# Second-layer output products as three products of halves, and earlier weight splits, in a two-layer decoder on eight cores

## The chip, the cores and the metric

The kernel runs on the 8 cores of one Trainium2 chip. The cores do not exchange data: each computes its own 128 rows of the result. The metric is the device time in microseconds (us) of the slowest core. A measurement of this kernel can tell a change from none at about 0.5%. The engines of a core are PE (TensorE, matrix products; PEld is its weight load), DVE (VectorE), ACT (ScalarE), POOL (GpSimd) and SP (SyncE, which issues all DMAs here). Each engine works through its own list of instructions in order and waits at semaphores.

## The reference, cut to what matters

```python
for layer in range(DEPTH):                      # two layers, SEQ = D_MODEL = 1024
    if layer < N_A_LAYERS:                      # layer A: differential causal attention, 8 heads
        shift, scale, gate = ada_modulation(c, a_ada_w[l], a_ada_b[l], 3)
        u = rms_norm(h, a_norm_g[l]) * (1 + scale) + shift
        q, k, v, z = jnp.split(u @ a_w_in[l], 4, axis=-1)
        q, k = rms_norm(q per sub-head), rms_norm(k per sub-head)
        o = diff_causal_attention(q, k, v, lam, slopes_a)
        o = rms_norm(o, a_subln_g[l]) * (1.0 - lambda_init)
        h = h + gate * ((o * jax.nn.silu(z)) @ a_w_out[l])
        k_s, v_s = keys and values made once from h for layer B
    else:                                       # layer B: sliding-window attention, 16 heads
        u = rms_norm(h, b_norm_g[l]) * (1 + scale) + shift
        q, z = jnp.split(u @ b_w_in[l], 2, axis=-1)
        o = sliding_window_sink_attention(rms_norm(q), k_s, v_s, b_sinks[l], slopes_b)
        h = h + gate * ((o * jax.nn.silu(z)) @ b_w_out[l])   # the output products of the title
```

Everything is float32.

## The kernel before

**Layer A** runs in units, one per head: unit u projects queries, keys, values and gates of head u for 8 row tiles (`project(u, i)`, i = 0 to 7), and in between the attention of head h = u - 1 is done (scores, exponentials, weights turned, weighed sums). The order of every engine's work is written out by hand; there is no scheduler.

**Products of halves.** A float32 weight chunk (128 x 512) lands in one of four `raw` buffers. ACT rounds it to a high half (`w_hi`, `split_high`, line 1012), and DVE or POOL subtracts to get the low half (`w_lo`, `split_low`, line 436). PE then makes three products, high by high, high by low and low by high (`three`, lines 613 to 615). A unit has eight such chunks; they are called c0 to c7 below, and chunk cj of unit u + 1 is number 8(u + 1) + j in the program. Before, POOL splits the even chunks c0, c2, c4, c6 and DVE the odd ones. `raw` has four buffers, so c4 to c7 are loaded only when c0 to c3 have been split; the list of loads (SP) also holds the modulation blocks (`load_ada`), which DVE multiplies and sums in `later_modulation` (line 1452).

**The boundary between two units.** At the end of unit u PE turns the first keys of head u (`turn_keys(2u)`, line 652, four transposes). ACT and DVE halve them (`keys_high`, `keys_low`), DVE splits chunks, takes masked maxima of the scores (`masked_max`, line 1534), and normalizes the second group of keys (`group_sums`, line 1482, and `group_norm`). PE meanwhile does `project(u, 7)`, the scores of the new head and `project(u + 1, 0)`, chunk by chunk, and then turns the second group of keys, `turn_keys(2u + 1)`. After that it runs on to the next `turn_keys`.

**After the last unit** come the output products of layer A (`out_a`), whose last six of the split chunks are read from `raw_out`, the gates' rows, and the norm of h (`row_squares` to `row_normed`), which PE turns in `turn_rows`.

**Layer B**: queries (`project_b`, a plain float32 product), keys and values, gates z (`project_gates`, products of halves since their chunks are split by `gates_high` on ACT and `gates_low` on DVE), attention in four groups (`b_scores`, `b_masked_max`, `b_exps`, `b_turn`, `b_weigh`, `b_out`), and the output products `out_products(part, halves)`: part 0 has four row chunks, parts 1 and 2 two each, for two halves of the columns. They are plain float32 products of `obT` (line 869); the profile has two records for each such product of 128 x 512.

Of the kernel before, what the change touches and what calls it, by code (L numbers as in the profile page):

```python
# [15 lines left out]
F32 = mybir.dt.float32  # L16
# [91 lines left out]
def build(nc, x_rows, par, par_rows, dist_a, dist_b, ada_w, w_all, w_b, w_kv, out):  # L108
    ctx = ExitStack()
    with ctx:  # L110
# [89 lines left out]
        def late(name, shape, dt=F32):  # L200
# [19 lines left out]
        obT = over(bias_at, "obT", [P, KD, P])  # L220
        ukv = over(e_at, "ukv", [P, KD, 2 * P])
# [20 lines left out]
                    + [wb_ring[:, s:s + RING + 1:RING, :] for s in [(8 * U_BQ + i) % RING for i in range(KD + 2)]])  # L242
# [54 lines left out]
        ub_high, ub_low = sem("ub_high"), sem("ub_low")  # L297
# [88 lines left out]
        def wb_pair(m):  # L386
            if m < KD:
                return wb_pairs[m]
            return bz_raw[m - KD] if m < 2 * KD else wb_pairs[m - KD]
# [52 lines left out]
        def _(sp):  # L442
# [8 lines left out]
            def load_wb(m):  # L451
# [9 lines left out]
                elif m < KD + 4:  # L461
                    for i in range(2):
                        slot_free(sp, 8 * U_BQ + 2 * (m - KD) + 2 + i)
                elif m < 2 * KD:
                    sp.wait_ge(*((wb_used, 4), (bq_mm, 1), (wb_used, KD + 3), (bq_mm, 2))[m - KD - 4])
                else:
                    c = m - 2 * KD
                    sp.wait_ge(*((wb_used, 2 * (KD - 1) + c + 1) if c < KD - 1 else (bz_mm, 1)))
# [38 lines left out]
            for u in range(1, A_HEADS):  # L507
# [10 lines left out]
                else:  # L518
                    for i in range(2, ADA_UNIT - 1):
                        load_ada(u, i)  # L520
                    load_w(k + 4)
                    load_ada(u, ADA_UNIT - 1)
                    load_w(k + 5)
                    if u + 1 < A_HEADS:
                        load_ada(u + 1, 0)
                    load_w(k + 6)
# [25 lines left out]
        def _(pool):  # L552
# [29 lines left out]
            for u in range(1, A_HEADS):  # L582
# [26 lines left out]
        def _(pe):  # L609
# [227 lines left out]
            out_a(0, 1, range(5, 6))  # L837
# [4 lines left out]
            out_a(0, 1, range(6, h))  # L842
# [4 lines left out]
            out_a(1, 1, range(0, 4))  # L847
# [23 lines left out]

            def project_gates(bank, half, chunks=range(KD)):
                for c in chunks:
                    p, s = (KD * half + c) // 2, c % 2
                    pe.wait_ge(w_low[p % 2], bz_count(p))
                    pe.matmul(ps[:, bank, :], ub_hi[:, c, :], bz_high[p][:, s, :], start=(c == 0), stop=False)
                    pe.matmul(ps[:, bank, :], ub_hi[:, c, :], bz_low[p][:, s, :], start=False, stop=False)
                    mm = pe.matmul(ps[:, bank, :], ub_lo[:, c, :], bz_high[p][:, s, :], start=False, stop=(c == KD - 1))
                    mm.then_inc(wb_used if c < KD - 1 else bz_mm, 1)
# [9 lines left out]
            out_a(1, 1, range(4, h))  # L889
# [27 lines left out]
            project_gates(0, 0)  # L917
# [4 lines left out]
            mm.then_inc(b_turned, 1)  # L922
            S_BANK = (4, 6)
# [84 lines left out]
        def _(act):  # L1008
# [223 lines left out]
            for u in range(2, A_HEADS):  # L1232
# [8 lines left out]
                out_high(h - 1)  # L1241
                exps(h, 0)
                copy_out(u, 1)
                copy_out(u, 2)
# [6 lines left out]
                roots(2 * u)  # L1251
                copy_out(u, 4)
                weights_out(h, 1)
                split_high(k + 8)
# [3 lines left out]
                split_high(k + 9)  # L1258
                out_roots(h)
                split_high(k + 10)  # L1260
# [10 lines left out]
            for j in range(8, 10):  # L1271
                split_high(k + j)
            keys_high(2 * h + 1)
            split_high(k + 10)
            out_high(h - 1)
# [115 lines left out]
            def gates_high(p):  # L1391
                wb_arrived(act, KD + p)
                act.activation(bz_high[p], bz_raw[p], ACT.Copy).then_inc(w_high[p % 2], 1)
# [4 lines left out]
            act.activation(flat(ub_hi[:, :, :]), flat(ub[:, :, :]), ACT.Copy).then_inc(ub_high, 1)  # L1398
# [22 lines left out]
            b_gate_in(0)  # L1421
            b_exps(0)
            b_weights_out(0)
            b_exps(1)
            b_weights_out(1)
            b_sinks(0)
            b_gate(0)
            b_exps(2)
            b_weights_out(2)
# [5 lines left out]
            ob_turn_out(1)  # L1435
# [3 lines left out]
        def _(dve):  # L1439
# [260 lines left out]
            for u in range(2, A_HEADS):  # L1700
# [33 lines left out]
                later_modulation(u, 7)  # L1734
# [4 lines left out]
            split_low(dve, k + 5)  # L1739
# [6 lines left out]
            keys_low(2 * h + 1)  # L1746
            split_low(dve, k + 9)
            out_low(h - 1)
# [154 lines left out]
            def gates_low(p):  # L1903
                dve.wait_ge(w_high[p % 2], bz_count(p))
                dve.tensor_tensor(bz_low[p], bz_raw[p], bz_high[p].bitcast(F32), ALU.subtract).then_inc(w_low[p % 2], 1)
# [8 lines left out]
            dve.wait_ge(ub_high, 1)  # L1914
# [9 lines left out]
            dve.tensor_copy(gcol[:, :, :], mod[:, M_B_GATE:M_B_GATE + KD].unsqueeze(2).to_broadcast([P, KD, P])).then_inc(gate_cols, 1)  # L1924
# [4 lines left out]
            b_sink_logits(0)  # L1929
            b_masked_max(2)  # L1930
            b_masked_max(3)
            b_sink_logits(1)
            b_out(0)
            b_clamp(1)

            dve.wait_ge(ob_turned, 1)
# [91 lines left out]
```

## Time and profile before

| what | value |
|---|---|
| median of 3 runs | 457.62 us (456.47 to 458.34) |
| the profiled execution | 457.1 us |
| its span on the slowest core (core 0) | 454.1 us |
| spans of the eight cores | 449.0 to 454.1 us |
| PE matmul busy | 429.1 us (94%) |
| DVE busy | 351.1 us (77%) |
| ACT busy | 264.3 us (58%) |
| POOL busy | 78.6 us (17%) |
| matmuls of `three` idle for a low half from DVE, whole span | 3.1 us |

The span is the time from the first to the last instruction of a core; the execution's own time is 3.0 us longer than the longest span. Busy shares are averages over stages with different limits. In a timeline the columns are start, duration, engine, line, operation, output and inputs, shapes, count, and in brackets the idle time just before and what ended it.

### The profile page before, as it was taken

The numbers are of one execution on the slowest core, as the hardware profiler recorded it, in microseconds if no ns is written. First come the engines' busy times: TensorE is split into PE (matmuls) and PEld (weight loads), VectorE is DVE, ScalarE is ACT, GpSimd is POOL, SyncE is SP. The second block draws the span as 40 slices with busy tenths as digits, with TensorE's granted clock in tenths as the row PEclk, the third lists the DMA queues.
The fourth block names the chain that finished last, engine by engine and source line by source line (L and its number), as shares of the span: only waits on it lengthen the run. The fifth ranks groups of instructions, "written<-read, shape, count | busy, mean of one in ns | idle before, by whom it ended". The sixth has DMA issues, their size and how long they took to land.

```text
span 454.1 us, 7666 instructions; the slowest of 8 cores (449.0 to 454.1 us)
## 1 busy us (share of the span) xinstructions
PE 429.1 (94%) x2728; PEld 370.6 (82%) x2728; DVE 351.1 (77%) x753; ACT 264.3 (58%) x614; POOL 78.6 (17%) x80
## 2 busy tenths in 40 slices
PE   5799899999999999999999999998999899998996
PEld 3788788998899799789969978996998686486862
DVE  1579995878997988989798898979868766587542
ACT  5777766665465474646547454654745847574730
POOL 0000042020023103303210330321033360000110
PEclk9999999999999999999999999999999899999999
DMA  8999982154435743752765376367406947719201
GB/s 200 314 321 340 315 232 61 25 137 113 147 94 162 209 154 105 188 205 94 169 205 157 99 201 193 94 167 205 140 24 156 316 166 211 287 58 276 95 0 46
DMA packets 28261, 75.85 MB, mean 167 GB/s; under 512 B 3008, under 2 KB 3264, under 8 KB 27968
## 3 DMA queue, kind: packets, MB, share of 16 engines
q1 hardware_dynamic: 28224, 75.37, 56.0%
q8 instruction: 21, 0.34, 0.3%
q14 instruction: 16, 0.13, 0.1%
HBM read 74.84 MB, written 0.52 MB: 166 GB/s over the span
## 4 chain that ended last, share of the span: by engine, by line
PE 68%; DVE 19%; ACT 5%; DMA 3%; issue 3%; SPq 1%; DVEq 0%; ACTq 0%
PE ps L613 12%; PE ps L615 12%; PE ps L614 12%; PE ps L869 6%; PE ps L686 6%; DVE w_lo L436 5%; DMA ada<-ada_w 3%; PE ps L667 3%; PE ps L677 3%; PE ps L668 3%; DVE adabuf L1452 2%; DVE ada L1452 2%; DVE e L1534 2%; PE ps L955 2%; PE ps L883 2%
## 5 line engine op out<-in xcount | busy, mean ns | idle before, releaser
L613 PE MATMUL ps<-w_hi,u_hi 128*128 128x256 f32 (+1 forms) x512 | 163.6, 320 | 5.3 <-DVE w_lo L436 3.1
L615 PE MATMUL ps<-w_hi,u_lo 128*128 128x256 f32 (+1 forms) x512 | 158.8, 310 | 0.0
L614 PE MATMUL ps<-w_lo,u_hi 128*128 128x256 f32 (+1 forms) x512 | 158.7, 310 | 0.0
L613 PEld LDWEIGHTS ps<-w_hi,u_hi 128*128 128x128 f32 x512 | 97.6, 191 | 14.9 <-DVE w_lo L436 6.1
L614 PEld LDWEIGHTS ps<-w_lo,u_hi 128*128 128x128 f32 x512 | 97.6, 191 | 5.6 <-issue 0.5
L615 PEld LDWEIGHTS ps<-w_hi,u_lo 128*128 128x128 f32 x512 | 97.4, 190 | 5.4
L1452 DVE CUSTOM_DVE_ANT_0 adabuf<-adabuf,c_silu,prm 128x1024 f32<-128x1024 f32 x52 | 82.0, 1579 | 0.0
L1064 ACT ACTIVATE e<-e,negm 128x1024 f32<-128x1024 f32 (+1 forms) x31 | 33.8, 1093 | 27.2 <-DVE negm L1534 27.2
L1012 ACT ACTIVATE w_hi<-raw 128x512 fp32r<-128x512 f32 x68 | 40.9, 622 | 14.7 <-DMA raw<-w_all 14.5
L436 POOL TENSOR_TENSOR w_lo<-raw,w_hi 128x512 fp32r<-128x512 f32 x27 | 37.8, 1401 | 62.3 <-ACT w_hi L1012 62.3
L1030 ACT ACTIVATE st<-ps 128x256 f32<-128x256 f32 x64 | 24.2, 387 | 29.7 <-PE ps L615 29.4
L436 DVE TENSOR_TENSOR w_lo<-raw,w_hi 128x512 fp32r<-128x512 f32 x41 | 35.9, 883 | 0.6 <-ACT w_hi L1012 0.3
L667 PE MATMUL ps<-kk,qst 128*128 128x512 f32 (+1 forms) x64 | 26.2, 410 | 2.4 <-issue 1.9
L686 PE MATMUL ps<-st,aT 128*128 128x128 f32 x226 | 27.7, 275 | 0.0
L686 PEld LDWEIGHTS ps<-st,aT 128*128 128x128 f32 x226 | 26.6, 192 | 0.2 <-ACT aT L1073 0.2
L668 PE MATMUL ps<-kk,qst 128*128 128x512 f32 (+1 forms) x64 | 25.0, 390 | 0.0
L1534 DVE CUSTOM_DVE_ANT_0 e<-ps,bias,negm 128x512 f32<-128x512 f32 x31 | 22.1, 748 | 2.9 <-PE ps L668 2.6
L1534 DVE CUSTOM_DVE_ANT_0 e<-ps,bias 128x512 f32<-128x512 f32 (+1 forms) x31 | 18.8, 625 | 4.6 <-PE ps L668 3.2
L1510 DVE TENSOR_TENSOR kk<-ps,kk 64x512 fp32r<-64x512 f32 x16 | 10.9, 684 | 14.2 <-ACT kk L1057 14.1
L566 POOL TENSOR_SCALAR ez<-ez 128x256 f32<-128x256 f32 x8 | 3.4, 426 | 99.0 <-ACT st L1030 99.0
L1551 DVE SCALAR_TENSOR_TENSOR e<-e,ratio 128x1024 f32<-128x1024 f32 (+1 forms) x15 | 19.3, 1289 | 0.5
L737 PE MATMUL ps<-x_diag,x_row 128*128 128x128 f32 x128 | 15.8, 280 | 3.7 <-DVE x_diag L1586 2.8
(254 smaller groups left out, 729.7 us busy)
## 6 DMA issues: line engine op xcount, KB each, us to landing
adabuf<-ada_w SPq DMA_DIRECT2D x52, 512.0 KB, 4.7
raw<-w_all SPq DMA_DIRECT2D x68, 256.0 KB, 4.4
wb_ring<-w_b SPq DMA_DIRECT2D x15, 512.0 KB, 11.3
ada<-ada_w SPq DMA_DIRECT2D x12, 512.0 KB, 13.5
x_row<-x_rows SPq DMA_DIRECT2D x8, 512.0 KB, 10.4
raw_out<-w_all SPq DMA_DIRECT2D x4, 512.0 KB, 7.9
raw<-w_b SPq DMA_DIRECT2D x3, 512.0 KB, 12.2
wb_u<-w_b SPq DMA_DIRECT2D x3, 512.0 KB, 16.7
```

What stands on the lines that cost most here:

```text
L436: eng.tensor_tensor(w_lo[:, w_slot(k), :], raw_chunk(k), w_hi[:, w_slot(k), :].bitcast(F32), ALU.subtract).then_inc(w_low[k % 2], 1)
L613: pe.matmul(o, s_hi, w_hi[:, s, t], start=start, stop=False)
L614: pe.matmul(o, s_hi, w_lo[:, s, t], start=False, stop=False)
L615: return pe.matmul(o, s_lo, w_hi[:, s, t], start=False, stop=stop)
L667: pe.matmul(o, qst[:, 0, 2 * t + s, :], kk[:, s, lo:hi], start=True, stop=False)
L668: mm = pe.matmul(o, qst[:, 1, 2 * t + s, :], kk[:, s, lo:hi], start=False, stop=True)
L686: mm = pe.matmul(weighed_out(h, t), turned_weights(h, t)[:, j * P:(j + 1) * P], st[:, V0 + NT * (h % 2) + j, :], start=(j == t), stop=(j = ...
L869: mm = pe.matmul(ps[:, bank, :], rows[:, c, :], wb_chunk(n), start=(c == 0), stop=(c == KD - 1))
L1012: act.activation(w_hi[:, w_slot(k), :], raw_chunk(k), ACT.Copy).then_inc(w_high[k % 2], 1)
L1064: act.activation(e, e, ACT.Exp, scale=-1.0, bias=negm[:, t, s:s + 1], accum_out=lsum[:, t, s:s + 1]).then_inc(exped, 1)
L1452: dve.tensor_tensor_reduce(weights, weights, c_silu[:, :], 1.0, prm[:, C_ADAB + j:C_ADAB + j + 1], ALU.mult, ALU.add, mod[:, j:j + 1]).the ...
L1534: dve.tensor_tensor_reduce(e, ps[:, score_bank(h, t, c) + s, lo - FW * c:hi - FW * c], bias[:, t, lo:hi], -1.0, negm[:, t, 2 + s:3 + s] if ...
```

## The change

1. In layer B the output products of parts 0 and 1 (six of eight row chunks) become products of halves, as the gates' are. The weight pairs are loaded into the buffers of the gates, split there in place by `gates_high(8)` to `(13)` on ACT and `gates_low(8)` to `(13)` on DVE, and the turned rows are halved on DVE (`ob_halves`). Part 2 stays a plain product. The copy of the second gate rows (`gtab`) goes from DVE to ACT.
2. In the units of layer A, c0 to c3 and c5 and c7 are now split by DVE, and POOL keeps c4 and c6. c0, c1 and c2 are split in the middle of the unit before; c5 follows c3 at the unit's end; the last modulation of a unit goes behind the first masked maxima of the next, and c7's split goes ahead of `group_sums`. The loads are reordered to match.
3. At the end of layer A, ACT halves the last keys before it splits the `raw_out` chunks, and two heads of `out_a(·, 1, ·)` stand earlier on PE. In layer B the last two chunks of the first gates' half stand behind the turning of the queries and keys.

```diff
             for u in range(2, A_HEADS):          # DVE
                 for s in range(2):
                     masked_max(h, 0, 0, s)
                 if u > 2:
-                    split_low(dve, k + 5)
+                    later_modulation(h, 7)
+                    split_low(dve, k + 7)
                     group_sums(2 * h + 1)
-                    split_low(dve, k + 7)
                     group_norm(2 * h + 1)
...
+                dve.wait_ge(w_low[0], 4 * u + 4)
+                split_low(dve, k + 8)
                 later_modulation(u, 3)
...
+                split_low(dve, k + 9)
                 later_modulation(u, 4)
...
+                split_low(dve, k + 10)
                 later_modulation(u, 6)
                 queries_low(u)
-                split_low(dve, k + 9)
...
                 split_low(dve, k + 11)
-                later_modulation(u, 7)
+                split_low(dve, k + 13)
...
-                    pool.wait_ge(w_low[0], 4 * (u + 1))
-                    for k in range(8 * (u + 1), 8 * (u + 2), 2):
+                    pool.wait_ge(w_low[0], 4 * u + 6)
+                    for k in range(8 * (u + 1) + 4, 8 * (u + 2), 2):
                         split_low(pool, k)
...
             split_high(k + 7)                    # ACT, after the last unit
-            for j in range(8, 10):
+            keys_high(2 * h + 1)
+            out_high(h - 1)
+            for j in range(8, 11):
                 split_high(k + j)
-            keys_high(2 * h + 1)
-            split_high(k + 10)
-            out_high(h - 1)
...
-            out_a(0, 1, range(5, 6))             # PE, after the last unit
+            out_a(0, 1, range(5, h))
             turn_last_out(0)
             pe.wait_ge(gate_cols, 1)
             pe.wait_ge(a_copied, 2 * A_HEADS)
             gate_as_rows(range(KD)).then_inc(gate_rows, 1)
-            out_a(0, 1, range(6, h))
...
-            out_a(1, 1, range(0, 4))
+            out_a(1, 1, range(0, 5))
...
+            def three_b(bank, hi, lo, c, n):
+                p, s = n // 2, n % 2
+                pe.wait_ge(w_low[p % 2], bz_count(p))
+                pe.matmul(ps[:, bank, :], hi[:, c, :], bz_high[p % KD][:, s, :], start=(c == 0), stop=False)
+                pe.matmul(ps[:, bank, :], hi[:, c, :], bz_low[p % KD][:, s, :], start=False, stop=False)
+                return pe.matmul(ps[:, bank, :], lo[:, c, :], bz_high[p % KD][:, s, :], start=False, stop=(c == KD - 1))
...
                 for half in halves:
-                    project_b(6 + half, U_OUT_B, obT, yb_mm, b_chunks(part), lambda c: out_b_place(half, c))
+                    if part < 2:
+                        for c in b_chunks(part):
+                            three_b(6 + half, obT_hi, obT_lo, c, 2 * KD + out_b_place(half, c))
+                    else:
+                        project_b(6 + half, U_OUT_B, obT, yb_mm, b_chunks(part), lambda c: out_b_place(half, c))
...
+            def ob_halves(part):                 # DVE, layer B
+                c = b_chunks(part)
+                rows, turned = slice(c[0], c[-1] + 1), groups(turned_out(part), P)
+                dve.wait_ge(ob_turned, part + 1)
+                dve.tensor_copy(obT_hi[:, rows, :], turned).then_inc(rows_high, 1)
+                dve.wait_ge(rows_high, part + 2)
+                dve.tensor_tensor(obT_lo[:, rows, :], turned, obT_hi[:, rows, :].bitcast(F32), ALU.subtract).then_inc(ob_copied, 1)
+
+            ob_halves(0)
             b_out(1)
+            gates_low(12)
+            ob_halves(1)
+            gates_low(13)
             b_out(2)
```

**DVE at a unit's boundary.** The first list is DVE's order before at the boundary between the fifth and the sixth unit: the low keys (kk), c3 (the first w_lo), the last modulation (adabuf), two masked maxima (e), c5, the sums, c7.

```order
L1510 TENSOR_TENSOR kk<-ps,kk 64x512 [waits k_high]
L1511 TENSOR_TENSOR kk<-ps,kk 64x512
L436 TENSOR_TENSOR w_lo<-raw,w_hi 128x512 [waits w_high_odd]
L1452 ISA adabuf,mod<-adabuf,c_silu,prm 128x1024 [waits ada_loaded1]
L1534 ISA e,negm<-ps,bias 128x512 [waits a_turned,halved,scored]
L1534 ISA e,negm<-ps,bias 128x512 [waits combined,halved,scored]
L436 TENSOR_TENSOR w_lo<-raw,w_hi 128x512 [waits w_high_odd]
L1482 TENSOR_REDUCE n_ssum<-sq 128x8 [waits n_sq]
L1484 TENSOR_SCALAR n_var<-n_ssum 128x8 [waits n_sum]
L436 TENSOR_TENSOR w_lo<-raw,w_hi 128x512 [waits w_high_odd]
L1443 TENSOR_TENSOR n_ysq<-n_y 128x8 [waits n_seed]
```

The same place in the changed kernel (its lines are numbered higher):

```order
L1528 TENSOR_TENSOR kk<-ps,kk 64x512 [waits k_high]
L1529 TENSOR_TENSOR kk<-ps,kk 64x512
L440 TENSOR_TENSOR w_lo<-raw,w_hi 128x512 [waits w_high_odd] x2
L1552 ISA e,negm<-ps,bias 128x512 [waits a_turned,halved,scored]
L1552 ISA e,negm<-ps,bias 128x512 [waits combined,halved,scored]
L1470 ISA adabuf,mod<-adabuf,c_silu,prm 128x1024 [waits ada_loaded1]
L440 TENSOR_TENSOR w_lo<-raw,w_hi 128x512 [waits w_high_odd]
L1500 TENSOR_REDUCE n_ssum<-sq 128x8 [waits n_sq]
L1502 TENSOR_SCALAR n_var<-n_ssum 128x8 [waits n_sum]
L1461 TENSOR_TENSOR n_ysq<-n_y 128x8 [waits n_seed]
```

c3 and c5 now stand together, the modulation has gone behind the maxima, and all three splits stand ahead of the sums; before, c7 stood behind them. Between c3 and the sums there were a modulation, two maxima and one split; now there are those and two splits.

**ACT after the last unit.** Before, ACT has the high keys (kk) behind two splits of `raw_out`:

```order
L1012 ACTIVATE w_hi<-raw 128x512 [waits w_used,w_loaded3]
L1012 ACTIVATE w_hi<-raw_out 128x512 [waits w_used,w_loaded0] x2
L1056 ACTIVATE kk<-ps 64x512 [waits scored,k_turned]
L1057 ACTIVATE kk<-ps 64x512
L1012 ACTIVATE w_hi<-raw_out 128x512 [waits proj,w_loaded1]
L1103 ACTIVATE oT_hi<-ps,prm 128x256 [waits o_s_turned]
```

And now, at the same place:

```order
L1068 ACTIVATE kk<-ps 64x512 [waits scored,k_turned]
L1069 ACTIVATE kk<-ps 64x512
L1115 ACTIVATE oT_hi<-ps,prm 128x256 [waits o_s_turned]
L1024 ACTIVATE w_hi<-raw_out 128x512 [waits w_used,w_loaded0] x2
L1024 ACTIVATE w_hi<-raw_out 128x512 [waits proj,w_loaded1]
```

The keys no longer stand behind instructions that wait for the DMA of `raw_out`.

**DVE near the end of layer B.** Before, from the clamp of the second gates (ez_b) on: the copy of part 0's turned rows, then `b_out(1)` and `b_out(2)` one after the other.

```order
L1901 TENSOR_SCALAR ez_b<-ez_b 128x512 [waits bz_exp]
L1937 COPY obT<-ps 128x512 [waits ob_turned]
L1887 TENSOR_TENSOR b_lsum<-b_lsum,b_esnk 128x4 [waits b_exped,b_sink_exped]
L1889 RECIPROCAL b_rl<-b_lsum 128x4 [waits b_denominator]
L1892 TENSOR_TENSOR ob_b<-ps,b_rl 128x256 [waits b_weighed,b_inverse]
L1896 TENSOR_TENSOR ob_b<-ob_b,z_b 128x256 [waits bz_gated,ob_half]
```

In the changed kernel:

```order
L1921 TENSOR_SCALAR ez_b<-ez_b 128x512 [waits bz_exp]
L1926 TENSOR_TENSOR w_lo<-wb_ring,w_hi 128x1024 [waits w_high_odd]
L1965 CAST obT_hi<-ps 128x512 [waits ob_turned]
L1967 TENSOR_TENSOR obT_lo<-ps,obT_hi 128x512 [waits rows_high]
L1907 TENSOR_TENSOR b_lsum<-b_lsum,b_esnk 128x4 [waits b_exped,b_sink_exped]
...
L1916 TENSOR_TENSOR ob_b<-ob_b,z_b 128x256 [waits bz_gated,ob_half]
L1926 TENSOR_TENSOR raw_r<-raw,raw_r 128x2x512 [waits w_high_even]
L1965 CAST obT_hi<-ps 128x256 [waits ob_turned]
L1967 TENSOR_TENSOR obT_lo<-ps,obT_hi 128x256 [waits rows_high]
L1926 TENSOR_TENSOR wb_u_r<-wb_u,wb_u_r 128x2x512 [waits w_high_odd]
L1907 TENSOR_TENSOR b_lsum<-b_lsum,b_esnk 128x4 [waits b_exped,b_sink_exped]
```

A split of a weight pair and the two halves of the turned rows stand where one copy stood, and `b_out(2)`, which begins with the last row, now stands behind an instruction that waits for PE's second turning of outputs.

## Rows read from the trace of the kernel before

**Rows 1.** Chain of waits, core 0, boundary of units: start, duration, engine, tile, line.
```profile
231.85 0.66 PE ps L652 x4
```

**Rows 2.** DVE timeline, core 0, the same boundary.
```profile
223.72 1.63 DVE L436 TENSOR_TENSOR w_lo<-raw,w_hi 128x512 fp32r<-128x512 f32 x1
225.28 1.27 DVE L1452 CUSTOM_DVE_ANT_0 adabuf<-adabuf,c_silu,prm 128x1024 f32<-128x1024 f32 x1
...
226.59 0.69 DVE L1534 CUSTOM_DVE_ANT_0 e<-ps,bias 128x512 f32<-128x512 f32 x1
...
227.82 1.36 DVE L436 TENSOR_TENSOR w_lo<-raw,w_hi 128x512 fp32r<-128x512 f32 x1
229.10 0.67 DVE L1482 TENSOR_REDUCE n_ssum<-sq 128x8 f32<-128x512 f32 x1
...
229.89 0.68 DVE L436 TENSOR_TENSOR w_lo<-raw,w_hi 128x512 fp32r<-128x512 f32 x1
```

**Rows 3.** PE timeline, core 0, the turnings of keys of units 2, 4, 5, 7.
```profile
141.74 0.60 PE L652 MATMUL ps<-ident,st 128*128 128x128 f32 x4
...
220.43 0.60 PE L652 MATMUL ps<-ident,st 128*128 128x128 f32 x4
...
260.40 0.60 PE L652 MATMUL ps<-ident,st 128*128 128x128 f32 x4
...
340.37 0.60 PE L652 MATMUL ps<-ident,st 128*128 128x128 f32 x4
350.27 0.60 PE L652 MATMUL ps<-ident,st 128*128 128x128 f32 x4
```

**Rows 4.** POOL timeline, core 0, early in the program and at the boundary.
```profile
63.13 1.74 POOL L436 TENSOR_TENSOR w_lo<-raw,w_hi 128x512 fp32r<-128x512 f32 x1
...
223.52 1.29 POOL L436 TENSOR_TENSOR w_lo<-raw,w_hi 128x512 fp32r<-128x512 f32 x1 [1.25 <-ACT w_hi L1012]
```

**Rows 5.** DVE timeline, core 0, early in the program: two splits in a row.
```profile
61.94 3.48 DVE L436 TENSOR_TENSOR w_lo<-raw_early,w_hi 128x512 fp32r<-128x512 f32 x2
```

**Rows 6.** ACT timeline, core 0: c7 at an earlier boundary, and the raw_out chunks.
```profile
149.65 0.63 ACT L1012 ACTIVATE w_hi<-raw 128x512 fp32r<-128x512 f32 x1 [0.70 <-DMA raw<-w_all]
...
351.97 1.15 ACT L1012 ACTIVATE w_hi<-raw_out 128x512 fp32r<-128x512 f32 x2 [2.67 <-DMA raw_out<-w_all]
```

**Rows 7.** PE timeline, core 0, end of layer A.
```profile
355.74 0.47 PE L667 MATMUL ps<-kk,qst 128*128 128x512 f32 x1 [1.91 <-issue]
...
369.78 0.33 PE L701 MATMUL ps<-ident,ob 128*128 128x128 f32 x1 [0.71 <-DVE ob L1778]
...
378.29 1.09 PE L860 MATMUL ps<-ident,h_hat 128*128 128x128 f32 x8 [0.91 <-ACT h_hat L1309]
```

**Rows 8.** One stretch, core 0: busy times, then granted clock, DMA share, GB/s.
```profile
356.50:359.80 3.30, 3.30 (x10) 2.51 (x9) 3.13 (x9) 2.24 (x4) 1.41 (x1) 0.52 0.99 313
```

**Rows 9.** PE timeline, core 0, layer B: gates in halves, then plain output products.
```profile
408.59 0.39 PE L876 MATMUL ps<-w_hi,ub_hi 128*128 128x512 f32 x1
...
409.27 0.39 PE L876 MATMUL ps<-w_hi,ub_hi 128*128 128x512 f32 x1
...
434.14 3.60 PE L869 MATMUL ps<-wb_ring,obT 128*128 128x512 f32 x8
437.57 1.89 PE L955 MATMUL ps<-v_b,eT_b 128*128 128x64 f32 x16
```

**Rows 10.** DVE timeline, core 0, layer B: a pair split, a row product.
```profile
410.11 1.22 DVE L1905 TENSOR_TENSOR late_r<-late_f,late_r 128x1024 fp32r<-128x1024 f32 x1
...
435.95 0.42 DVE L1892 TENSOR_TENSOR ob_b<-ps,b_rl 128x256 f32<-128x256 f32 x1
```

**Rows 11.** Spans of the cores.
```profile
core 6: 453.1 us, clock 0.991
```

**Rows 12.** PE timeline, core 6: the unit-2 turning of keys, and the late scores.
```profile
142.85 0.60 PE L652 MATMUL ps<-ident,st 128*128 128x128 f32 x4
...
355.58 0.47 PE L667 MATMUL ps<-kk,qst 128*128 128x512 f32 x1 [1.78 <-issue]
```

More of the change, by code:

```diff
@@ L220, in build @@
         obT = over(bias_at, "obT", [P, KD, P])
+        obT_hi = over(bias_at, "obT_hi", [P, KD, P], F32R)
+        obT_lo = over(bias_at + 4 * KB, "obT_lo", [P, KD, P], F32R)
         ukv = over(e_at, "ukv", [P, KD, 2 * P])
@@ L241, in build @@
                     + [over(at, f"wb_late{n}", [P, 2, FW])[:, :, :] for n, at in enumerate((kk_at + 4 * KB, st_at + 9 * KB))]
-                    + [wb_ring[:, s:s + RING + 1:RING, :] for s in [(8 * U_BQ + i) % RING for i in range(KD + 2)]])
+                    + [wb_ring[:, s:s + RING + 1:RING, :] for s in [(8 * U_BQ + i) % RING for i in range(2)]])
         raw_r = over(raw_at, "raw_r", [P, RAW, FW], F32R)
@@ L388, in wb_pair @@
                 return wb_pairs[m]
-            return bz_raw[m - KD] if m < 2 * KD else wb_pairs[m - KD]
+            if m < 3 * KD - 2:
+                return bz_raw[m % KD]
+            return late_f[:, :, (m % 2) * FW:(m % 2 + 1) * FW]
         def wb_chunk(n):
@@ L518, in _ @@
                 else:
-                    for i in range(2, ADA_UNIT - 1):
+                    for i in range(2, ADA_UNIT - 2):
                         load_ada(u, i)
                     load_w(k + 4)
+                    load_ada(u, ADA_UNIT - 2)
+                    load_w(k + 5)
+                    load_w(k + 6)
                     load_ada(u, ADA_UNIT - 1)
-                    load_w(k + 5)
                     if u + 1 < A_HEADS:
                         load_ada(u + 1, 0)
-                    load_w(k + 6)
                     load_w(k + 7)
@@ L870, in project_b @@
                     mm.then_inc(wb_used if c < KD - 1 else done, 1)
+            def three_b(bank, hi, lo, c, n):
[4 more added lines that the diff above has]
+                return pe.matmul(ps[:, bank, :], lo[:, c, :], bz_high[p % KD][:, s, :], start=False, stop=(c == KD - 1))
             def project_gates(bank, half, chunks=range(KD)):
                 for c in chunks:
[L874 to L879, printed above, removed]
+                    three_b(bank, ub_hi, ub_lo, c, KD * half + c).then_inc(wb_used if c < KD - 1 else bz_mm, 1)
             def keys_values(t):
@@ L888, in _ @@
             turn_last_out(1)
-            out_a(1, 1, range(4, h))
+            out_a(1, 1, range(5, h))
             pe.wait_ge(o_split, A_HEADS + 1)
@@ L916, in _ @@
             pe.wait_ge(ub_low, 1)
-            project_gates(0, 0)
+            project_gates(0, 0, range(6))
             turn_b_queries(1)
@@ L922, in _ @@
             mm.then_inc(b_turned, 1)
+            project_gates(0, 0, range(6, KD))
             S_BANK = (4, 6)
@@ L1241, in _ @@
                 out_high(h - 1)
+                split_high(k + 8)
                 exps(h, 0)
                 copy_out(u, 1)
+                split_high(k + 9)
                 copy_out(u, 2)
@@ L1392, in gates_high @@
                 wb_arrived(act, KD + p)
-                act.activation(bz_high[p], bz_raw[p], ACT.Copy).then_inc(w_high[p % 2], 1)
+                act.activation(bz_high[p % KD], bz_raw[p % KD], ACT.Copy).then_inc(w_high[p % 2], 1)
             b_squares(0)
@@ L1397, in _ @@
             act.wait_ge(h_turned, 4)
-            act.activation(flat(ub_hi[:, :, :]), flat(ub[:, :, :]), ACT.Copy).then_inc(ub_high, 1)
+            act.activation(flat(ub_hi[:, :, :]), flat(ub[:, :, :]), ACT.Copy).then_inc(rows_high, 1)
             gates_high(0)
@@ L1421, in _ @@
             b_gate_in(0)
+            gates_high(8)
+            gates_high(9)
             b_exps(0)
@@ L1424, in _ @@
             b_exps(1)
+            gates_high(10)
             b_weights_out(1)
@@ L1428, in _ @@
             b_exps(2)
+            gates_high(11)
             b_weights_out(2)
@@ L1434, in _ @@
             b_weights_out(3)
-            ob_turn_out(1)
+            gates_high(12)
+            gates_high(13)
+            act.wait_ge(gate_rows, 2)
+            act.activation(gtab[:, 1, :], flat(ps[:, B_TURN:B_TURN + 2, :]), ACT.Copy).then_inc(gate_done, 1)
             ob_turn_out(2)
@@ L1738, in _ @@
                 masked_max(h, 0, 0, s)
-            split_low(dve, k + 5)
             group_sums(2 * h + 1)
@@ L1929, in _ @@
             b_sink_logits(0)
+            dve.tensor_copy(gcol[:, :, :], mod[:, M_B_GATE:M_B_GATE + KD].unsqueeze(2).to_broadcast([P, KD, P])).then_inc(gate_cols, 1)
+            gates_low(8)
             b_masked_max(2)
+            gates_low(9)
+            gates_low(10)
             b_masked_max(3)
```

23 lines of the change are left out of this document (9 added, 14 removed).

## The prediction

> **What bounds the kernel now.** I read the spans first, then the chain of waits of core 0, then the timelines of the engines around the places that the change touches. Times are core 0's unless another core is named.
>
> PE is busy 94% of the span, so a change pays only where PE waits or where it has fewer products to make. The chain of waits shows one kind of place per unit where PE isn't the bound: it starts `turn_keys(2u + 1)` at 231.85 [rows 1] only when the normalized keys are there. Call X the start of `turn_keys(2u)` in the same boundary, here 220.43 [rows 3]. The stretch from X to the second turning is then 11.42 us long. From the second turning to the next X (260.40 [rows 3]) PE works without a long wait: 28.55 us. Five boundaries are changed in full, between X = 141.74 and X = 340.37 [rows 3]: 198.63 us, less five times 28.55, leaves 55.88, or 11.18 us for a mean boundary.
>
> The timeline of DVE shows of what the 11.42 consist [rows 2]: the split of c3 (223.72, it lasts 1.63), the last modulation (225.28), two maxima (226.59 to 227.82, so 1.23), the split of c5 (1.36), the sums (229.10). From the sums to the second turning it is 2.75, and the split of c7 lies inside that, in the time in which ACT makes the roots. A split alone takes 0.68 (c7's, 229.89 [rows 2]). c3's took 1.63 because POOL had begun c4's 0.2 us sooner, at 223.52 for 1.29 [rows 4]. Early in the program POOL and DVE both have splits waiting: DVE takes 3.48 for two in a row [rows 5], and POOL's beside them 1.74 [rows 4]. Two engines that both split take turns, and each split then costs about 1.7.
>
> **The change, part by part.**
>
> *The boundary.* Before the sums, DVE now has c3, c5, two maxima, the modulation and c7. c3 has the same place and the same neighbour on POOL, so it ends at X + 4.85 as before (225.28 less 220.43). c5 now comes right behind it. ACT halves c3 to c6 one behind the other at about 0.57 each (1.15 for two [rows 6]); c4's half was there at 223.52, when POOL began, so c5's and c6's follow by about 224.7, since their buffers were freed in the middle of the unit. POOL ends c4 at 224.81 and has c6 waiting. That is the early program's case, so I take 1.7 for c5: X + 6.55. The other end of its cost is 0.68. The maxima end at X + 7.78. The modulation takes 1.31 (225.28 to 226.59 [rows 2]): X + 9.09. c7's buffer is freed by c3's split; at X = 141.74 its half began, on its DMA, at 149.65 and took 0.63 [rows 6], which is X + 8.54 and so in time. Its split adds 0.61: X + 9.70. With 2.75 from the sums to the turning, the second turning comes at X + 12.45. The split of c7 was hidden by ACT's roots; now it lies on the path, and the roots have nothing beside them. Five times 12.45 less 55.88 is **+6.37 us**. (With 0.68 for c5, c7's landing at X + 8.54 is last and the turning comes at X + 11.9.)
>
> The Trainium skill ("SBUF — State Buffer", section "SBUF: two separate sides") says that VectorE and GpSimd share a pair of ports as a lock: of a VectorE operation with two inputs in SBUF and a GpSimd one that reads SBUF, whichever starts first holds it for its whole length. By that rule c5 waits for all of c6, which speaks against placing c5 there; the trace agrees, with 1.63 against 0.68 for the same split.
>
> *The last boundary* has no modulation, and c7 stays behind the sums. DVE has c3, c5 and the maxima ahead of them: X + 7.78, turning at X + 10.53. Before it was 350.27 less 340.37 [rows 3], 9.90. **+0.63.**
>
> *In the middle of the units* DVE gets the splits of c0 and c2 from POOL, 1.4 us per unit. PE is bound there by its own products; I cost it at nothing, covered by DVE's idle time (77% busy). If that cover is gone, c0 is late for `project(u + 1, 0)` by its own 0.68.
>
> *End of layer A.* ACT had the last keys behind two splits of `raw_out` chunks that waited 2.67 for their DMA [rows 6], and the scores that need these keys started after 1.91 of idle PE [rows 7]. The keys are now ahead: **-1.91**. Right after that idle time PE was granted 0.52 for 3.30 us [rows 8], that is the lower of its levels, 1.2 GHz; at full clock this stretch is 3.30 times 0.48 shorter: **-1.58**. With the scores earlier, the weights are wanted earlier, and the maxima and exponentials behind them come next; I take **+0.45** of new waiting (0, if they keep up, to 0.7, the wait of the next row of that kind [rows 7]). Two waits, for ob (0.71) and for h_hat (0.91) [rows 7], get a head of `out_a` more ahead of them, 0.68 each by three products of halves (409.27 less 408.59 [rows 9]): 1.36 of 1.62 at most, **-1.25** taken, -0.7 if only one is covered.
>
> *Layer B's tail.* A plain product takes 0.857: four from 434.14 to 437.57 [rows 9]. Three of halves take 0.68. Twelve row chunks by halves of columns give -2.1. Against it stands DVE's new order: `b_out(2)` is now behind `ob_halves(1)`, which waits for PE's second turning, and behind `gates_low(13)`. From that turning on DVE has two operations like the 0.42 one, a pair split of 1.22 and a row division and product of 0.42 each with two small ones [rows 10]: about 3.65 with the turning itself. PE has the turning and four times three products, 2.96. It waits 0.7 where it waited for nothing before `turn_outputs(2)`. Net **-1.4**; -2.1 if the split finds its half early and DVE gains on it, -0.5 if ACT's halves of the last pairs are late. The splits `gates_high(8)` to `(13)` and `gates_low(8)` to `(11)` go into idle time that ACT (58% busy) and DVE have in this stage, and I cost them at nothing; without that cover each is 1.2 ahead of exponentials or maxima.
>
> *Sum.* 6.37 + 0.63 - 1.91 - 1.58 + 0.45 - 1.25 - 1.4 = +1.3, and core 0's span goes from 454.1 to 455.4. It isn't the slowest any more. Once every boundary takes the same time from its X, a core that reaches its first changed boundary late stays late: core 6, now at 453.1 [rows 11], has its first X at 142.85 [rows 12], 1.11 after core 0's. That gives 456.5. PE now idles at every boundary: where the keys didn't hold it up it went from X to the turning in 9.90 (the last boundary), so 2.55 of the 12.45 are idle, about 0.5 for c7 and, close behind, 2.05 for the keys. An idle time of 1.91 was followed by the low clock on core 0; one of 1.78, on core 6, was not [rows 7, 8, 12]. So a boundary may cost nothing more or 1.58 more; over five of them I count one such fall on the slowest core, 458.1. With the 3.0 between span and execution that is **461 us**. The profiled execution took 457.1, against 457.62 for the median of the runs, so the sum stands 0.5 below the runs at most.
>
> **The rivals.**
>
> 1. *c5 isn't held up* (about the same). If POOL's c6 comes only when c5 is done, the turning is at X + 11.8 to 11.9: five times 11.85 is 59.25, +3.4 instead of +6.37; without falls of the clock core 6 comes to 453.5 and the execution to 456.5. For it: in the boundary shown POOL did not collide with c7's split. Against it: c6's half is there when POOL ends c4.
>
> 2. *DVE gets ahead of POOL* (faster). POOL begins c4 only 0.2 us ahead of c3's split [rows 2, 4]. If it slips by that, c3 and c5 take 0.63 each, the maxima end at X + 5.8, the modulation at X + 7.1, and c7, freed a microsecond sooner, is split at X + 8.2: turning at X + 10.95. That is five times 0.23 less than now instead of 6.37 more. With the +0.63 of the last boundary turned to about -0.9, core 0 comes to 446 to 447 and the slowest core to about 448.8, so 451.8 in all. It decides once c3's split begins first in most boundaries. Against it: the order in which ACT and DVE come to the splits of c3 and c4 is unchanged.
>
> 3. *The clock falls at most boundaries* (much slower). Five falls at 1.58 instead of one: 461 plus 6.3, about 467.
>
> 4. *The tail goes wrong* (slower): `gates_high(8)` or `(9)` stands ahead of the first exponentials of layer B and waits for its DMA. That puts its whole wait, by the 2.67 that `raw_out` cost [rows 6], on top: about 463.
>
> **How the numbers follow.** About 0.5% (2.3 us) is what a measurement of this kernel can tell from no change. The forecast's mechanism, DVE's path longer by c7 and by turns with POOL, has 0.58: with one to three falls of the clock 0.32 (461 to 464), without any 0.26 (459.4, on the border). Rival 1 has 0.18, rival 2 0.14, rival 3 0.05, rival 4 0.05. Faster: rival 2 and a third of rival 1, 0.2. Slower: the falls, half of the rest of the forecast, rivals 3 and 4, and none of rival 1, taken down a little for gains in the tail that I may have bounded too low: 0.48. Same: 0.32. The range leaves out the far ends of rivals 2 and 3: 452.5 to 466.5. The forecast's own is 459 to 464.
>
> **What would show it.** The boundary: the second low split of DVE in a row (c5) at 1.6 to 1.8, c7's split directly ahead of the sums, the sums at X + 9.7, and the second turning at X + 12.4 with an idle time of PE in front of it that ends on `st`; if c5 takes 0.7, rivals 1 or 2 hold. End of layer A: no idle PE ahead of the late scores, and full clock behind them. Tail: 2.73 from the first to the last product of a column half of part 0, and about 0.7 of waiting for ob_b at the third turning of outputs. Clock: granted values below 0.9 behind the boundaries. I am wrong if POOL and DVE don't take turns, or if PE's stretches in the middle of the units, taken as unchanged, hold waits that the earlier c0 to c2 remove.

## The result, and the profile after

| | before | after |
|---|---|---|
| median of the runs | 457.82 us (456.47 to 458.34) | 462.80 us (461.73 to 463.42) |
| ratio, 95% interval | | 1.011 [1.0074, 1.0146] |
| span of core 0 and of the slowest core | 454.1, 454.1 us | 460.4, 460.9 us (core 6) |
| DVE, POOL busy | 351.1, 78.6 us | 364.3, 63.6 us |

In some runs the cores of a die show a lower granted clock and the time is some per cent longer (0.93 to 0.94 on cores 2 and 3 in one of the four runs of the changed kernel, 476.0 us); all times and ratios here, the experiments' too, are of the other runs. The change costs 1.1%; the forecast was 461, slower.

The same boundary in the changed kernel, DVE's timeline of core 0 (the answer to [rows 2]); the first turning of keys is now at X = 225.90:

```profile
229.18 3.41 DVE L440 TENSOR_TENSOR w_lo<-raw,w_hi 128x512 fp32r<-128x512 f32 x2
232.63 0.69 DVE L1552 CUSTOM_DVE_ANT_0 e<-ps,bias 128x512 f32<-128x512 f32 x1
...
233.85 1.28 DVE L1470 CUSTOM_DVE_ANT_0 adabuf<-adabuf,c_silu,prm 128x1024 f32<-128x1024 f32 x1
...
235.06 0.69 DVE L440 TENSOR_TENSOR w_lo<-raw,w_hi 128x512 fp32r<-128x512 f32 x1
235.66 0.68 DVE L1500 TENSOR_REDUCE n_ssum<-sq 128x8 f32<-128x512 f32 x1
```

POOL beside it, c4 and c6 in one row:

```profile
229.05 3.00 POOL L440 TENSOR_TENSOR w_lo<-raw,w_hi 128x512 fp32r<-128x512 f32 x2 [11.10 <-ACT w_hi L1024]
```

c3 and c5 take 3.41 for two, as the two early splits did (3.48, [rows 5]). The sums begin at X + 9.76. PE's timeline shows what that costs:

```profile
225.90 0.60 PE L657 MATMUL ps<-ident,st 128*128 128x128 f32 x4
...
235.80 0.50 PE L618 MATMUL ps<-w_hi,u_hi 128*128 128x512 f32 x1 [0.64 <-DVE w_lo L440]
...
238.42 0.66 PE L657 MATMUL ps<-ident,st 128*128 128x128 f32 x4 [1.65 <-DVE st L1517]
```

PE waits 0.64 for c7 and 1.65 for the keys, and the second turning is at X + 12.52. All forty boundaries of this kind, five on each of eight cores, lie between 12.50 and 12.53; before they lay between 10.73 and 11.86. The last boundary of a core, which has no modulation, is not among them.

After some boundaries the clock fell. Two stretches of one microsecond behind the second turning of unit 2 (core 0's at 153.62), core 0 first, then the same stretch on core 3; columns as in [rows 8]:

```profile
155.60:156.60 1.00, 1.00 (x4) 0.73 (x3) 0.73 (x2) 0.97 (x3) 0.00 (x0) 0.50 0.65 96
```
```profile
155.60:156.60 1.00, 1.00 (x6) 0.73 (x5) 0.97 (x3) 0.13 (x1) 0.00 (x0) 1.00 0.12 39
```

Core 0 was granted 0.50, the 1.2 GHz level, and did 4 products where core 3, at 2.4 GHz, did 6. From one second turning to the next X core 0 took 30.13, 29.64, 30.10, 28.54 and 28.55 us. The first and the third hold a fall of the clock, of 1.58 and 1.55 over the undisturbed 28.55. The second, 1.09 over it, does not: the granted clock was 1.00 from 196.26 to 225.90. There DVE waited for the DMA of a modulation block, the combined weights (e) came later, and PE waited for them. DVE, then PE, core 0:

```profile
204.51 1.28 DVE L1470 CUSTOM_DVE_ANT_0 adabuf<-adabuf,c_silu,prm 128x1024 f32<-128x1024 f32 x1 [1.88 <-DMA adabuf<-ada_w]
```
```profile
208.00 1.09 PE L682 MATMUL ps<-ident,e 128*128 128x128 f32 x8 [0.85 <-DVE e L1569]
```

On all cores nine of the forty stretches are longer than 29 us: six with a fall (two each on cores 0 and 6, one each on 1 and 2), and three with such a wait of PE, of 0.49 to 0.85 (one each on cores 0, 1 and 6). Before, none was longer than 28.6.

The last boundary and the end of layer A on PE, core 0 (the answers to [rows 3, 7]):

```profile
350.66 0.60 PE L657 MATMUL ps<-ident,st 128*128 128x128 f32 x4
358.84 0.41 PE L672 MATMUL ps<-kk,qst 128*128 128x384 f32 x1 [0.96 <-DVE negm L1552]
361.73 0.60 PE L657 MATMUL ps<-ident,st 128*128 128x128 f32 x4
371.50 1.09 PE L682 MATMUL ps<-ident,e 128*128 128x128 f32 x8 [0.27 <-DVE e L1569]
378.21 0.33 PE L706 MATMUL ps<-ident,ob 128*128 128x128 f32 x1 [0.23 <-DVE ob L1798]
386.28 1.09 PE L864 MATMUL ps<-ident,h_hat 128*128 128x128 f32 x8 [0.25 <-ACT h_hat L1320]
```

The wait of 1.91 ahead of the late scores is gone, and the waits for ob and h_hat are 0.23 and 0.25 where they were 0.71 and 0.91. New is 0.96 ahead of the first group of scores after the last X. In the tail, the first product of part 0, the work that follows the four chunks, and the third turning of outputs:

```profile
441.66 0.47 PE L880 MATMUL ps<-w_hi,obT_hi 128*128 128x512 f32 x1
...
444.50 1.89 PE L963 MATMUL ps<-v_b,eT_b 128*128 128x64 f32 x16
...
449.94 0.44 PE L974 MATMUL ps<-ident,ob_b 128*128 128x128 f32 x2 [0.56 <-DVE ob_b L1916]
```

Four chunks take 2.84 where they took 3.43 [rows 9], and ahead of the third turning of outputs PE waits 0.56 for DVE.

Core 0's 6.3 us more are thus: five boundaries 62.60 against 55.88, +6.7; two falls of the clock +3.1; the wait for the combined weights +1.1; the last boundary 11.07 against 9.90, +1.2; from the second turning of the last unit to the end of the span 98.67 against 103.83, -5.2; a start 0.6 earlier.

### The profile page after: what moved, and what is told of

Same layout as the page of the kernel before. It is cut to its first block, busy times and chain, and to the rows that moved or that the text cites. A ratio compares the mean times of both kernels' runs of the same rounds, so it can differ in the third digit from the quotient of the medians.

```text
span 460.9 us, 7710 instructions; the slowest of 8 cores (455.3 to 460.9 us)
## 1 busy us (share of the span) xinstructions
PE 431.3 (94%) x2740; PEld 376.4 (82%) x2740; DVE 364.3 (79%) x773; ACT 269.3 (58%) x620; POOL 63.6 (14%) x68
## 4 chain that ended last, share of the span: by engine, by line
PE 63%; DVE 21%; ACT 5%; DMA 5%; issue 4%; SPq 1%; DVEq 0%; ACTq 0%
PE ps L618 11%; PE ps L619 11%; PE ps L620 11%; PE ps L691 5%; DVE w_lo L440 5%; PE ps L873 4%; DMA ada<-ada_w 3%; DVE adabuf L1470 3%; PE ps L682 3%; PE ps L672 2%; DVE e L1552 2%; PE ps L673 2%; DVE ada L1470 2%; PE ps L657 2%; PE ps L963 2%
## 5 line engine op out<-in xcount | busy, mean ns | idle before, releaser
L619 PEld LDWEIGHTS ps<-w_lo,u_hi 128*128 128x128 f32 x512 | 98.7, 193 | 5.8 <-issue 0.5
L620 PEld LDWEIGHTS ps<-w_hi,u_lo 128*128 128x128 f32 x512 | 98.5, 192 | 5.6
L1470 DVE CUSTOM_DVE_ANT_0 adabuf<-adabuf,c_silu,prm 128x1024 f32<-128x1024 f32 x52 | 66.3, 1278 | 1.6 <-DMA adabuf<-ada_w 1.6
L440 DVE TENSOR_TENSOR w_lo<-raw,w_hi 128x512 fp32r<-128x512 f32 x53 | 48.3, 925 | 0.6 <-ACT w_hi L1024 0.3
L440 POOL TENSOR_TENSOR w_lo<-raw,w_hi 128x512 fp32r<-128x512 f32 x15 | 22.3, 1501 | 67.5 <-ACT w_hi L1024 67.5
L672 PE MATMUL ps<-kk,qst 128*128 128x512 f32 (+1 forms) x64 | 25.8, 404 | 1.4 <-DVE negm L1552 1.3
L673 PE MATMUL ps<-kk,qst 128*128 128x512 f32 (+1 forms) x64 | 24.3, 379 | 0.0
L1528 DVE TENSOR_TENSOR kk<-ps,kk 64x512 fp32r<-64x512 f32 x16 | 10.9, 684 | 16.4 <-ACT kk L1069 16.3
L1054 ACT ACTIVATE n_y<-n_var 128x12 f32<-128x12 f32 (+1 forms) x16 | 3.3, 209 | 31.2 <-DVE n_var L1502 31.2
```

What stands on the lines that cost most here:

```text
L440: eng.tensor_tensor(w_lo[:, w_slot(k), :], raw_chunk(k), w_hi[:, w_slot(k), :].bitcast(F32), ALU.subtract).then_inc(w_low[k % 2], 1)
L619: pe.matmul(o, s_hi, w_lo[:, s, t], start=False, stop=False)
L620: return pe.matmul(o, s_lo, w_hi[:, s, t], start=False, stop=stop)
L672: pe.matmul(o, qst[:, 0, 2 * t + s, :], kk[:, s, lo:hi], start=True, stop=False)
L673: mm = pe.matmul(o, qst[:, 1, 2 * t + s, :], kk[:, s, lo:hi], start=False, stop=True)
L1470: dve.tensor_tensor_reduce(weights, weights, c_silu[:, :], 1.0, prm[:, C_ADAB + j:C_ADAB + j + 1], ALU.mult, ALU.add, mod[:, j:j + 1]).the ...
```

## The experiments

Times of each are set against runs of the kernel before on the same chip. The boundaries are read as above, as the time between two turnings of keys.

**1. The units as before, the rest of the change kept.** The main lines, out of ten places that go back:

```diff
-                    later_modulation(h, 7)
-                    split_low(dve, k + 7)
+                    split_low(dve, k + 5)
                     group_sums(2 * h + 1)
+                    split_low(dve, k + 7)
```

> The kernel after, but with the order of the units of layer A (splits, modulations, loads) as before; the products of halves in layer B and the new order at the end of layer A stay. Theory (all of the loss lies at the boundaries of the units): the boundaries of core 0 return to 10.75 to 11.9 us, the stretches between them to 28.55, and from the last second turning of keys to the end of the span it takes about 98.7 as in the kernel after, against 103.8 before. The span of core 0 is then about 449 us and the execution about 452.5, or 1.1% below the kernel before. Rival (the end of the program only gains because the units hand it their data later, with loads and splits more advanced): the stretch after the last turning goes back to 102 to 104 and the time to within 0.3% of before.

Measured: 452.08 us, ratio 0.9911 [0.9887, 0.9934]. Core 0 has boundaries of 10.74 to 11.58, no fall of the clock on any core, and 98.60 from the last turning to the end. The loss lies in the units, and the end of the program gains independently of them.

**2. The products of halves alone.** The kernel before with layer B's part only; this takes from the first experiment what the change does at the end of layer A, for example:

```diff
-            keys_high(2 * h + 1)
-            out_high(h - 1)
-            for j in range(8, 11):
+            for j in range(8, 10):
                 split_high(k + j)
+            keys_high(2 * h + 1)
+            split_high(k + 10)
+            out_high(h - 1)
```

> The kernel before with only the layer-B part of the change: the output products of six row chunks in halves, their splits and copies. Theory: 2.1 us of shorter products less about 0.7 of a new wait ahead of the third turning of outputs: 1.4 us less, so a ratio of about 0.997. Rival (the splits in ACT's and DVE's lists delay exponentials and maxima of layer B by as much): ratio 1.000 or above, and PE waits of 1 us or more between the first scores of layer B and the first output product.

Measured: 454.19 us, ratio 0.9951 [0.9932, 0.9969]. By the trace the part is worth 1.0: on cores where the late scores had no wait the end took 100.85 and 100.93 before (cores 4 and 7) and takes 99.82 and 99.88 here (cores 0 and 3). The interval of the ratio says 1.4 to 3.1 us. Where the rest comes from stays open.

**3. c5 behind the maxima**, and **4. POOL's c6 waiting for c5**, two ways to take c5 out of POOL's way:

```diff
-                split_low(dve, k + 13)
...
+                    split_low(dve, k + 5)
                     later_modulation(h, 7)
```
```diff
-                    for k in range(8 * (u + 1) + 4, 8 * (u + 2), 2):
-                        split_low(pool, k)
+                    split_low(pool, 8 * (u + 1) + 4)
+                    pool.wait_ge(w_low[1], 4 * u + 7)
+                    split_low(pool, 8 * (u + 1) + 6)
```

> The kernel after with one move at each boundary: DVE's split of c5 stands behind the two masked maxima and not right behind c3. Theory (DVE and POOL take turns when both have a split waiting): c5 takes 0.7 to 0.9 instead of 1.7, c7's landing ends last, the second turning comes 11.6 us after the first instead of 12.5, the last boundary goes from 11.07 to about 10; with that 5.7 us less on core 0, and up to 4.2 more if the falls of the clock go with the shorter idle time: 453 to 457.5. Rival (the amount of work on DVE ahead of the sums sets the boundary, wherever c5 stands): the boundaries stay at 12.5 and the time at 463.

> The kernel after with one wait more on POOL: the split of c6 starts only when DVE's split of c5 is done; DVE's order is untouched. Theory (taking turns with POOL makes c5 slow): c3 1.6 and c5 0.65, the second turning about 11.6 us after the first, the time as with c5 moved behind the maxima, 453 to 458. Rival (two splits in a row are slow on DVE by themselves, or DVE's amount of work decides): c5 stays at 1.7, the boundary at 12.5, the time at 463 or above.

Measured: 457.51 us, ratio 1.0031 [1.0009, 1.0052], and 456.63 us, ratio 1.0024 [0.9993, 1.0054]; the kernel after has 1.011. In the fourth, DVE's order and work are those of the kernel after, and only POOL's c6 is held back. DVE, then POOL, core 0:

```profile
226.20 2.31 DVE L440 TENSOR_TENSOR w_lo<-raw,w_hi 128x512 fp32r<-128x512 f32 x2
```
```profile
226.07 1.30 POOL L440 TENSOR_TENSOR w_lo<-raw,w_hi 128x512 fp32r<-128x512 f32 x1 [11.26 <-ACT w_hi L1025]
228.60 1.30 POOL L440 TENSOR_TENSOR w_lo<-raw,w_hi 128x512 fp32r<-128x512 f32 x1 [1.23 <-DVE w_lo L440]
```

Two splits take 2.31 instead of 3.41: c3 is still slow, beside c4 (1.71), and c5 is not (0.68). That is the case for taking turns: the same two instructions cost 1.1 less when POOL has nothing to split. The boundaries are 11.6 to 11.8 on core 0 here and 11.5 to 11.9 with c5 moved, and the last one 9.96 and 9.87. On core 5 three of the five in the fourth, and two in the third, are at 12.4 or more: there ACT waited 3.3 to 3.4 us for c7's DMA. On the other cores it waits 2.3 to 2.8 for it, and in most of their boundaries c7's landing now ends last: that is why only 0.6 to 1.1 of c5's 1.1 comes back there.

**5. c7 behind the sums.**

```diff
-                    split_low(dve, k + 7)
                     group_sums(2 * h + 1)
+                    split_low(dve, k + 7)
```

> The kernel after with c7's split moved back behind the sums, into the time in which ACT makes the roots. Theory (DVE's path from c3 to the sums sets the boundary, and c7 ahead of the sums is 0.6 of it): the sums begin 9.1 us after the first turning and not 9.8, the second turning comes at 11.8 to 11.9 instead of 12.5; 3.3 less on core 0 (not at the last boundary, where c7 stood behind the sums already), more if falls of the clock go too: 457 to 460. Rival (c7 itself is what PE waits for): PE now waits for c7 longer than it gains on the keys, and the boundary stays at 12.4 or above.

Measured: 460.96 us, ratio 1.011 [1.0081, 1.0138]: no gain, although every boundary is at 11.90 to 11.93, as expected. PE's waits of one boundary, core 0:

```profile
235.05 0.50 PE L618 MATMUL ps<-w_hi,u_hi 128*128 128x512 f32 x1 [1.44 <-DVE w_lo L440]
...
236.27 0.66 PE L657 MATMUL ps<-ident,st 128*128 128x128 f32 x4 [0.25 <-DVE st L1517]
```

The 0.6 per boundary was given back in the stretches between boundaries: 13 of the 40 are longer than 29 us, against 9 of 40 in the kernel after. Eleven of the 13 hold a fall of the clock, ten of them right behind the boundary; on cores 0, 1 and 5 PE waits 1.84, 1.95 and 1.11 for the combined weights, again behind a modulation whose DMA was late (the eleventh fall, core 1's, follows that wait). Core 2, which had neither, has a span of 452.5; the cores of the kernel after that had neither (3, 4, 5, 7) have 455.3 to 457.5. In the third experiment 2 of 40 hold a fall, in the fourth 3; with boundaries of 10.7 to 11.9 before, and in experiments 1 and 2, none does. Each count is of one profiled execution.

**6. All three at once**: c5 behind the maxima, c7 behind the sums, and the last modulation ahead of the low keys. **7.** The same with the last pair's split moved in the tail. Only the edits that are new:

```diff
                 out_norm(h)
+                later_modulation(u, 7)
                 keys_low(2 * u)
...
-            ob_halves(1)
             gates_low(13)
+            ob_halves(1)
```

> The kernel after with DVE's path at the boundary shortened in three places: c5 behind the maxima, c7 behind the sums, and the last modulation of the unit ahead of the low keys, where DVE waits 1.29 us for ACT. Theory: sums at X + 6.9, c7's landing still ends at about X + 8.3, the second turning 10.2 to 10.4 us after the first, against 12.5 in the kernel after and 10.7 to 11.6 with the units as before; hardly a fall of the clock. Slowest core near 446, execution near 449, ratio to the kernel before 0.983, and below that of the kernel with the units' order as before (0.991). Rival (earlier splits of c0 to c2 hold no gain of their own, and the modulation ahead of the low keys delays the scores by its length): boundaries at 11 or above or the stretches between them above 28.8, ratio 0.991 or more.

> The same as the shortened boundary, and in the tail the split of the last pair ahead of the halves of the second turned rows, in 1.2 us in which DVE waits for PE. Theory: the wait of 0.56 us ahead of the third turning of outputs goes, 0.5 us less than without it. Rival: the split begins too late (its high half comes from ACT) and the halves of the rows are late in its place: a wait of PE ahead of the products of part 1, no gain.

Measured: 450.94 us, ratio 0.9885 [0.9835, 0.9936], and 449.16 us, ratio 0.9836 [0.9771, 0.99], from two runs, with the tail. The two intervals overlap, so what the tail gives is read from the traces alone. DVE at the boundary in the seventh, core 0, first turning at 218.21:

```profile
218.69 1.28 DVE L1470 CUSTOM_DVE_ANT_0 adabuf<-adabuf,c_silu,prm 128x1024 f32<-128x1024 f32 x1
...
224.47 0.69 DVE L440 TENSOR_TENSOR w_lo<-raw,w_hi 128x512 fp32r<-128x512 f32 x1
225.07 0.68 DVE L1500 TENSOR_REDUCE n_ssum<-sq 128x8 f32<-128x512 f32 x1
...
226.72 0.69 DVE L440 TENSOR_TENSOR w_lo<-raw,w_hi 128x512 fp32r<-128x512 f32 x1 [0.76 <-ACT w_hi L1024]
```

The sums begin at X + 6.86, and now c7's high half, which waited for its DMA, comes last. Core 0's boundaries are 10.27 to 10.46, and no core had a fall of the clock; on cores 1, 2, 5 and 6 some are at 11 and more, one at 12.07. The ratio was above the 0.983 expected for the sixth: its core 4, one of the slowest, has a boundary of 12.41 in which c7's high half waited 4.67 us for its DMA. The tail move takes the wait of 0.56 away (98.65 to 97.77 from the last turning to the end).

**8. Old units with the modulation moved**, on the same chip as **9.**, the seventh's kernel once more:

```diff
                 out_norm(h)
+                later_modulation(u, 7)
                 keys_low(2 * u)
                 split_low(dve, k + 11)
-                later_modulation(u, 7)
```

> Units as in the kernel before (POOL keeps the even chunks, c5 behind the maxima, c7 behind the sums), with one move: the last modulation of the unit ahead of the low keys. The ends of layer A and layer B are those of the change, with the last pair's split ahead of the second halves of the rows. Theory (DVE's path at the boundary is all that counts, the earlier splits bring nothing of their own): without the modulation's 1.3 on the path the boundary is bounded by c7's landing and split, 10.0 to 10.6, as with the earlier splits and the shortened path; ratio 0.980 to 0.986, the same as that kernel within the intervals. Rival (the earlier splits do carry weight: POOL's late splits of c4 and c6 hold PE up once the path is short): boundaries stay at 10.7 or above, with waits of PE for low halves of even chunks, and the ratio stays near 0.990.

> The kernel with the earlier splits, the shortened path and the changed tail once more, on the same chip as the one with the old units, so that the two compare. Theory: both within 0.3% of each other. Rival: this one is faster by 0.5% or more.

Measured: 453.46 us, ratio 0.994 [0.9919, 0.9961], against 450.09 us, ratio 0.9862 [0.9837, 0.9888]. My theory fell: the earlier splits do carry weight. Core 0 of the eighth, DVE, POOL and PE:

```profile
221.53 1.83 DVE L1469 CUSTOM_DVE_ANT_0 adabuf<-adabuf,c_silu,prm 128x1024 f32<-128x1024 f32 x1
```
```profile
220.98 1.29 POOL L440 TENSOR_TENSOR w_lo<-raw,w_hi 128x512 fp32r<-128x512 f32 x1 [4.77 <-ACT w_hi L1023]
```
```profile
224.88 0.47 PE L671 MATMUL ps<-kk,qst 128*128 128x512 f32 x1 [0.98 <-issue]
```

With the old units POOL still has a split there, and the modulation takes 1.83 beside it, not 1.28. The low keys come later: by DVE's timeline they end at 224.78, and PE, idle for 0.98, begins the scores at 224.88; core 0's boundaries stay at 10.9 to 11.0. The earlier splits by DVE had emptied that place of POOL's work. Whether they must be DVE's, or whether it is enough that POOL's stand elsewhere, no run separates. The rival's waits for even chunks didn't show: on core 0 PE's idle time ahead of the products of split weights was 2.1 in all, and it ended on the low halves of the rows at the start of the program.

## Why the prediction was right, and where a size was off

**The boundary**, +6.37, measured +6.7 on core 0. The order of DVE, the turns with POOL (1.7 per split), c7 landing in time and the second turning at X + 12.45 came as worked out; experiment 4 shows that POOL makes c5 slow, and experiment 5 that c7's 0.6 lies on the path one for one. Of c5's 1.1, experiments 3 and 4 gave back 0.6 to 1.1 (core 5 aside): the rest was covered by c7's landing, close behind. Rivals 1 and 2 are out. The Trainium skill's rule ("SBUF — State Buffer", section "SBUF: two separate sides"), by which the engine that starts first holds the shared ports for the whole instruction, agrees with 3.41 against 2.31, and with the modulation's 1.83 against 1.28 beside POOL's split.

**The falls of the clock**, +1.58 for one on the slowest core, was the term that was mis-sized most. Cores 0 and 6 had two each, +3.1 on either, and cores 3, 4, 5 and 7 none, at the same boundaries and with waits equal to 0.05 us. I had one observation of a fall and one without to go by, so the number of falls was a guess. Experiment 5 shows that the idle time summed over a boundary doesn't decide either: with 1.69 the clock fell behind 10 of 40, with 2.29 behind 6 of 40. What does stays open. Rival 3, five falls, did not come: no core had more than two.

**The last boundary**, +0.63, measured +1.2, by another way than I worked out. The keys were ready in time; what came late was the release of the score bank by the maxima (0.96 ahead of `scores`), which c5 had been put ahead of. I had followed only the path to the sums. With c5 behind the maxima (experiment 3) the boundary is 9.87 again.

**The end of layer A and the tail**, together -5.7, measured -5.2 on core 0. The scores' wait and the fall behind it went as said; the new wait for the weights was 0.27 (0.45 said), and ob and h_hat gave 1.1 (1.25 said). The tail gave 1.0 by the trace, not 1.4: each run of four chunks saves 0.59, not 0.7, since the first product of a run takes 0.31 to the next one's start and not 0.23. The new wait was 0.56, not 0.7.

**The middle of the units** I costed at nothing. For most stretches that held, 28.5 to 28.8 as before, though DVE is busy for 13 us more over the span. For three of the forty it did not: PE waited 0.49 to 0.85 for the combined weights behind a modulation that waited 1.56 to 1.88 for its DMA, and the stretches are 0.8 to 1.1 longer. The same came in experiment 5; the kernels with other boundaries have no such wait. Why that DMA was late is not shown.

**The slowest core** was core 6 as forecast, at 460.9 and not 458.1; the second fall (1.5) and the wait for the combined weights (0.8) are most of that. That it was core 6 was luck. I took it from core 6's late start, but the core that starts late changes from run to run: the latest first X was core 6's before (142.85), core 2's in the changed kernel (142.42) and core 5's in experiment 3 (143.87). In the changed kernel core 6 came last because it had two falls and one wait; in its two other runs the slowest were cores 5 and 7.

## What to carry to other kernels

Look at which path a wait of the bounding engine ends on before giving that path's engine more work. Here DVE was idle 21% of the time, and an earlier split still cost PE its own length at every boundary (c7, 0.6), and more than as much again where another engine wanted the same kind of operation (c5 took 1.78, not 0.68). The same splits, with the operations of the boundary in another order, were a gain (0.9862 instead of 1.011; the units as before gave 0.9911, and 0.994 with their modulation moved; the tail's move, 0.9 us by the traces, is in the first and the last of these): where on the engine an operation stands, and what the neighbour engine does then, decided the sign.

## What the runs showed of the hardware that I had not expected

The granted clock fell after a boundary on some cores and not on others, with the same waits (6 of 40), and with less idle time per boundary it did not fall less often (10 of 40 in experiment 5). A long stretch alone does not show a fall: three of nine ran at a granted clock of 1.00 and held a wait. And POOL's split slows not only DVE's splits but also the modulation, an operation of another kind with two operands in SBUF: 1.83 against 1.28. The kernel before had this already, in the middle of its units: 40 of its 416 modulations on eight cores took 2.3, core 0's at 175.62 for one, where POOL had begun a split at 175.13. The changed kernel has none over 1.29. The masked maxima, which read scores from PSUM, took no longer beside POOL's split (0.68 to 0.75 either way).
